# The last token tile of a fused encoder layer's down projection, cut into column pieces of 512, 256 and 256

**Profile.** The page is one execution under the profiler, slowest core; times in us unless marked ns, Lnnn a source line. Parts: engine busy times, 40 slices in busy tenths (PEclk is TensorE's granted clock), DMA queues, the critical chain, the costliest instruction groups (busy, mean ns, idle before and its releaser), DMA issues.

```text
span 955.0 us, 16529 instructions; the slowest of 8 cores (952.1 to 955.0 us)
## 1 busy us (share of the span) xinstructions
PE 932.9 (98%) x5686; PEld 446.5 (47%) x5686; DVE 395.4 (41%) x622; ACT 336.1 (35%) x561; POOL 214.8 (22%) x290
## 2 busy tenths in 40 slices
PE   4899999999999999999999999999999999999998
PEld 2466644444554444444444444444444444444443
DVE  3476657666555555787843221111111221122111
ACT  3366566377877876023233210011101111011100
POOL 4242048833222322755411400000000000000000
PEclk9899999999999999999999999999999999999999
DMA  8976664488637962799877972200022000310012
GB/s 197 230 179 124 111 127 88 80 159 185 151 80 140 216 144 70 180 247 304 229 164 155 172 116 88 88 1 1 1 98 79 1 1 20 113 45 0 1 45 88
DMA packets 62978, 107.78 MB, mean 113 GB/s; under 512 B 21937, under 2 KB 37809, under 8 KB 62514
## 3 DMA queue, kind: packets, MB, share of 16 engines
q1 hardware_dynamic: 50514, 69.89, 24.3%
q0 software_dynamic: 12384, 36.84, 23.8%
HBM read 107.84 MB, written 27.83 MB: 142 GB/s over the span
## 4 chain that ended last, share of the span: by engine, by line
PE 96%; DMA 2%; DVE 1%; issue 1%; POOL 0%; ACT 0%; DVEq 0%; ACTq 0%; POOLq 0%; SPq 0%
PE ps L574 32%; PE ps L668 16%; PE ps L341 15%; PE ps L464 12%; PE ps L544 6%; PE ps L520 3%; PE ps L528 3%; PE ps L416 2%; PE ps L481 2%; PE ps L440 2%; DMA WvA<-w_va 1%; PE ps L497 1%; PE ps L332 1%; PE ps L556 1%; PE ps L373 1%
## 5 line engine op out<-in xcount | busy, mean ns | idle before, releaser
L574 PE MATMUL ps<-hT,WGU 128*128 128x512 bf16 x1408 | 306.0, 379 | 0.0
L574 PEld LDWEIGHTS ps<-hT,WGU 128*128 128x128 bf16 x1408 | 137.3, 98 | 165.5
L1023 ACT ACTIVATE sgb<-ps 128x512 f32<-128x512 f32 x88 | 52.5, 597 | 359.9 <-PE ps L574 359.9
L818 DVE TENSOR_TENSOR uT<-ps,sgb 128x512 bf16<-128x512 f32 x88 | 60.9, 692 | 247.8 <-ACT sgb L1023 247.8
L668 PE MATMUL ps<-WD,uT 128*128 128x512 bf16 x704 | 152.6, 379 | 0.0
L464 PE MATMUL ps<-hT,wgr 128*128 128x512 bf16 x512 | 133.1, 382 | 0.6 <-DVE qq L717 0.6
L668 PEld LDWEIGHTS ps<-WD,uT 128*128 128x128 bf16 x704 | 68.7, 98 | 83.2
L892 DVE TENSOR_TENSOR x2t<-ps,x2t 128x1024 f32<-128x1024 f32 x16 | 19.6, 1225 | 132.1 <-PE ps L668 132.1
L1131 POOL TENSOR_SCALAR sg<-th 128x512 bf16<-128x512 f32 x64 | 41.3, 649 | 133.7 <-ACT th L972 86.4
L464 PEld LDWEIGHTS ps<-hT,wgr 128*128 128x128 bf16 x512 | 39.5, 97 | 52.0 <-issue 19.5
L956 ACT ACTIVATE PR<-ps 128x768 bf16<-128x768 f32 (+2 forms) x80 | 54.2, 684 | 17.4 <-PE ps L416 14.7
(11 more groups left out here) (107 smaller groups left out, 959.4 us busy)
## 6 DMA issues: line engine op xcount, KB each, us to landing
xt<-xe SPq DMA_DIRECT2D x29, 512.0 KB, 7.3
WGU<-w_gu POOLq DMA_DIRECT2D x22, 512.0 KB, 8.6
gts<-sg SPq DMA_DIRECT2D x64, 128.0 KB, 3.6
gl<-gts SPq DMA_DIRECT2D x32, 256.0 KB, 7.7
out<-xt SPq DMA_DIRECT2D x16, 512.0 KB, 8.3
x2t<-out SPq DMA_DIRECT2D x16, 512.0 KB, 3.4
out<-x2t SPq DMA_DIRECT2D x16, 512.0 KB, 2.6
WD<-w_dn POOLq DMA_DIRECT2D x22, 256.0 KB, 20.2
```

The costliest lines, as they stand in the source:

```text
L574: ins = PE.matmul(bank(2 * s + half), lhsT=WGU[j][:, half, c, :], rhs=hT[:, c, u * 512:(u + 1) * 512], start=(c == 0), stop=(c == 7))
L818: DVE.tensor_tensor(out=uT[j][:], in0=bank(2 * s + 1), in1=sgb[s][:], op=ALU.mult).then_inc(s_u, 1)
L1023: ACT.activation(out=sgb[s][:], in_=bank(2 * s), func=AF.Silu).then_inc(s_silu, 1)
```

**Timings so far.**

| | us |
|---|---|
| median of 3 runs | 959.02 |
| the three runs | 958.67, 959.02, 960.21 |
| the profiled execution's own time | 956.07 |
| its span, slowest core (core 0) | 955.0 |
| spans of the eight cores | 952.1 to 955.0 |
| TensorE (PE) busy | 932.9, 98% of the span |
| VectorE (DVE), ScalarE (ACT), GpSimd (POOL) busy | 395.4, 336.1, 214.8 |

**Reference program.**

```
h = rms_norm(x, norm_ffn)
u = silu(h @ w_gate) * (h @ w_up)     # 2816 hidden columns = 22 chunks of 128
x = x + u @ w_down                    # 1024 columns: the down projection and the last sum
```

**Modification.** For the last tile (tile 15, tokens 1920 to 2047 of the core) the two column halves become three pieces: columns 0 to 511 in bank 6, 512 to 767 in bank 7, 768 to 1023 in bank 4. Each piece is accumulated over the 22 chunks, counts up `s_dmm`, is added by VectorE in an instruction of its own, and is stored by SP in a DMA of its own (256, 128 and 128 KB; rows of 2, 1 and 1 KB). Bank 4 was used by tile 14, so TensorE waits for tile 14's add ahead of the third piece. VectorE's wait for the loaded tile stands once, ahead of the three. The other 15 tiles are as before.

```diff
--- before.py
+++ after.py
@@ -317,6 +317,7 @@
     X2_AT = {STEPS.index(("X", t, 1)) + 6: t + 4 for t in range(NT - 4)}
     H2_AT = {STEPS.index(("X", t, 1)) + 2: t for t in range(NT)}
     TR_AT = {STEPS.index(("X", t, 1)) + 5: t for t in range(NT)}
+    LAST = [(6, 0, 512), (7, 512, 256), (4, 768, 256)]
     AFTER = {u: ([(0, j) for j in range(NG, NFC)] if u == 0 else [(u, j) for j in range(NFC)]) for u in range(4)}
 
 
@@ -659,6 +660,15 @@
                     PE.wait_ge(s_res, 32)
                 else:
                     PE.wait_ge(s_fin, tile - 1)
+                if tile == NT - 1:
+                    for piece, (bk, c0, w) in enumerate(LAST):
+                        if piece == 2:
+                            PE.wait_ge(s_fin, tile)
+                        for j in range(NFC):
+                            ins = PE.matmul(bank(bk)[:, 0:w], lhsT=uT[j][:, i * 128:(i + 1) * 128],
+                                            rhs=WD[j][:, c0:c0 + w], start=(j == 0), stop=(j == NFC - 1))
+                        ins.then_inc(s_dmm, 1)
+                    continue
                 for c in range(2):
                     for j in range(NFC):
                         if i == 0 and c == 0:
@@ -887,6 +897,13 @@
                     h2_scale(15)
             for i in range(4):
                 tile = 4 * u + i
+                if tile == NT - 1:
+                    DVE.wait_ge(s_x2l[tile % 2], 16 * (tile // 2 + 1))
+                    for piece, (bk, c0, w) in enumerate(LAST):
+                        DVE.wait_ge(s_dmm, tile + 1 + piece)
+                        v = x2t[tile % 2][:, c0:c0 + w]
+                        DVE.tensor_tensor(out=v, in0=bank(bk)[:, 0:w], in1=v, op=ALU.add).then_inc(s_fin, 1)
+                    continue
                 DVE.wait_ge(s_dmm, tile + 1)
                 DVE.wait_ge(s_x2l[tile % 2], 16 * (tile // 2 + 1))
                 DVE.tensor_tensor(out=x2t[tile % 2][:], in0=bank(4 + 2 * (i % 2), 2), in1=x2t[tile % 2][:],
@@ -1373,13 +1390,16 @@
                 x2_load(X2_AT[i])
         x2t_load(0)
         x2t_load(1)
-        for tile in range(NT):
+        for tile in range(NT - 1):
             SP.wait_ge(s_fin, tile + 1)
             SP.dma_start(out=out[tile * 128:(tile + 1) * 128, :], in_=x2t[tile % 2][:]).then_inc(s_ost[tile % 2], 16)
             if tile + 2 < NT:
                 x2t_load(tile + 2)
+        for piece, (_, c0, w) in enumerate(LAST):
+            SP.wait_ge(s_fin, NT + piece)
+            SP.dma_start(out=out[(NT - 1) * 128:, c0:c0 + w], in_=x2t[1][:, c0:c0 + w]).then_inc(s_ost[1], 16)
         SP.wait_ge(s_ost[0], 128)
-        SP.wait_ge(s_ost[1], 128)
+        SP.wait_ge(s_ost[1], 16 * (7 + len(LAST)))
 
 
     PT_DONE = [max(j for j in range(32) if pv_unit(j) // 10 == n // 10 and pv_unit(j) - 3 <= n <= pv_unit(j)) + 1
```

**Outcome.** Run time stayed within half a per cent, down by 0.18%.

The change takes 957.64 us (median of 22 runs) against 958.82 us for the kernel before (22 runs). The ratio is 0.9982, with a 95% interval of 0.9975 to 0.9988: a gain of 1.7 us (1.2 to 2.4), within 0.2%. The medians are over all runs; the ratio leaves out one run of 986 us before and four of 1031 to 1139 us after, in which the cores of one die had a lower granted clock, and the means of the others are 959.03 and 957.33 us. The forecast was 957.3 us and -1.77 us.

A forecast was written before the change was run, and what follows sets the result against it. TensorE's matmul stream, busy 98% of the span, and the serial piece after it bound the kernel. +0.08 - 0.80 - 0.07 - 0.98 = -1.77 us, from a median of 959.02, gave 957.3 us, range 956.2 to 958.7.

The forecast's parts named there:

- within 0.2%: Whole kernel: the time would not be told from no change, a bound of 1.9 us; chance 0.59.
- the last store: After the last add: a final store of 128 KB instead of 512 KB lands in 1.72 us, not 2.7; -0.98 us.
- Matmuls: Last tile: 22 matmuls of 512 columns and 44 of 256 replace 44 of 512; +0.08 us.
- DVE's waits: After the last matmul: one VectorE wait instruction is left in place of two; -0.07 us.
- TensorE's new wait: Ahead of the last tile's third piece: the wait for tile 14's add has 5.6 us of slack; zero cost.
- The last add: After the last matmul: an add of 256 columns, 0.425 us, replaces one of 1024, 1.225 us; -0.80 us.
- The store keeps its price: Rival, final store to out: it lands in 2.35 us and gains only 0.39; sum -1.18, 957.8 us; chance 0.15.
- The clock: Rival, last tile's small matmuls: double-density weight loads lower TensorE's clock; net +3.1 us, 962.1 us; chance 0.04.
- Nothing to be seen: Rival, end of the kernel: the serial end shrinks but the runs' time does not follow; 959.0 us; chance 0.06.
- faster: Whole kernel: the measured gain would fall beyond the 0.2% bound, 1.9 us; chance 0.35.

The follow-up runs named there:

- the two halves: The change with two pieces of 512 columns instead of three pieces, each added and stored by itself; ratio 0.9986 to the kernel before.
- the free bank: The change with its third piece in bank 0, without TensorE's wait for tile 14's add; ratio 0.9981 to the kernel before.
- The quarters of 256: The kernel before with tiles 1 to 15's down projection in four column quarters of 256, one add and store per tile; ratio 1.0024.
- the matmuls in pieces: The kernel before with only the last tile's matmuls in pieces of 512, 256 and 256 columns, one add and one store; ratio 1.0009.

**Why the prediction was right.**

The forecast of "within 0.2%" and its sum held: -1.77 us forecast, -1.67 in the tail, -1.7 in the times. The mechanism held as well: the tail is paid for the columns left. One term of the sum, the last store, was mis-sized. By its own steps:

- **Matmuls, +0.08, and DVE's waits, -0.07.** "To last add" is 9.49 us for 9.50: together -0.01, for the forecast +0.01. Alone, the matmuls cost 0.05 where they were tried, and the two halves, which have the shorter wait and no small matmuls, come 0.07 sooner. The pace read from one group of eight was slightly high: 0.1092 us over 88 matmuls, for 0.1096.
- **TensorE's new wait, zero.** Shown with the free bank: 11.86 for 11.85.
- **The last add, -0.80.** 1.23 to 0.42. The row of line 752 (425 ns) was the right one to take.
- **The last store, -0.98: mis-sized.** It is 0.86 (2.80 to 1.94). The step took the gate store that landed in 1.7 us as the likeness of a store to `out`, which lands 1.8 us after its issue. The gate store's DMA view, 366 to 369 us in slices of 0.075 us, shows where they part:

```profile
...
GB/s 0 0 0 0 0 0 0 191 287 355 369 328 192 28 0 0 0 0 0 0 0 0 0 0 0 0 0 0 0 0 0 0 0 0 0 0 0 0 0 0
...
```

Issued at 365.7, it starts to move data after 0.8 us and moves them for 0.5 us, as the last store of the change does, and some 0.4 us later it is seen to land; for the store to `out` it is about 0.5. The slices only just resolve this 0.1 us, and why the store to `out` ends later was not tested. The bounds (0.6 to 1.1) held the term.
- **The store keeps its price** (forecast 0.15): not so. It would have been a tail of 13.53 - 1.18 = 12.35 us. The sizes tried lie near one line: from the end of the last add to the end of the span 1.69 us for 64 KB, 1.94 for 128, 2.13 for 256, 2.80 for 512. A line through the outer two has 1.11 us for 448 KB, about 410 GB/s, on a fixed 1.53 us; the two between lie within 0.1 us of it. The fit in the Trainium skill's DMA page (DMA: Bandwidth & Descriptors, "Anatomy of one DMA"; 2.0 us and 436 GB/s, for DMAs issued from GpSimd) has much the same slope. Its fixed part is larger than the 1.53 us that these stores from SP show.
- **The clock** (0.04): not so; it was 1.00 in the change's last 5 us, and with 15 tiles of that load density it was 1.00 still.
- **Nothing to be seen** (0.06): the interval of the ratio ends at 0.9988, so the runs' time followed the tail; for the free-bank kernel, the same but for one wait, the mean span of the cores fell by 1.7 us.

The predicted 957.3 us hung on the starting time too: it was taken off a median of three runs, 959.02 us, and 22 runs gave 958.82. That the total came within 0.4 us of the measured 957.64 is in part luck, for the three runs lay 1.5 us apart. The chance put on "faster" (0.35) came from how near the sum lay to the bound, and there the 0.1 us too much in the store term pushed the wrong way.

**What to carry to other kernels.**

When one engine is busy for 98% of the span, look at the two ends: what follows the last matmul is serial, and each of its steps (sum, store) is paid for the columns that are left then, so cut the last tile and send the earlier pieces ahead. Half of the gain was in the add and half in the store, the first cut brought three quarters of it, and by the line through the sizes tried some 1.5 us of store stays however small the piece is made. For changes of 0.2% compare a stretch from an event both kernels share, over all cores: here it resolved 0.05 us where the times resolved 1 to 2. Then check with the mean span of all cores over many runs, for a stretch is blind to what happens outside it.

**What the runs showed that was not expected.**

- What comes before the down projections scatters by more than the change is worth: the profiled core of the change was 5.08 us behind the one of before at the first down projection, and from there to tile 14 not 0.01 us was gained or lost. Some 1.8 us of the lag is there by 60 us, where the granted clock was lower, and 2.8 us come at 440 us, where VectorE waits 4.46 us for a load of x. Why the clock fell further and why that load came late was not looked into.
- Three stores issued one behind the other took 0.22 us longer than one store of the same 512 KB (3.02 against 2.80 us from the add to the end), with the later data moving at some 340 GB/s instead of 400. Whether that is the shorter rows or the stores' being in flight together was not separated.
- The quarters of 256 and the matmuls in pieces cost 0.5 to 0.6 us more in the mean span over the runs than in their traces' down projections.
